# Latent chunks with the contraction outside, token rows spread over them, and three weight units of the second layer loaded in the first's end

## What was changed

The weights of the latents are laid out by rows of the contraction: 16 units of 128 x 576 in place of ten of 128 x 1024, and the 64 rotary columns are loaded once. TensorE takes row after row and adds each into five banks. In the rotary bank one set of 128 weight columns holds the high and the low part side by side, so that it takes two matmuls a row; ScalarE and VectorE join the two halves at the end. The input arrives in nine parts, the first two of one row. The column sums move into the query latents, and the loads of the token rows for the input norm, and their squares, get another order. Three `bin` units (positions 50 to 52 of the second layer's list) leave the ring and get a place of their own, loaded among the `wo` units. The four residual loads share a semaphore.

```diff
@@ -84,15 +84,28 @@
 FREQS = ROPE // 2
 TW = TAB // TAB_PARTS
 XQ_UNITS, XQ_CH = 4, 4
-XK_UNITS, XK_CH = 8, 2
+XK_PARTS = (0, 1, 2, 4, 6, 8, 10, 12, 14, KD)
+XK_UNITS = len(XK_PARTS) - 1
+CKV_W = LORA + ROPE
 SQ_RING = 2
 SQUARES = [("xw", i) for i in range(4)] + [("xs", i) for i in range(2 * TT)]
-SQUARES_AFTER = {7: 2, 9: 2, 11: 1, 13: 1, 16: 1, 18: 1, 25: 1, 26: 1, 29: 1, 31: 1}
-SQUARED_AT_LATENT = {1: 2, 2: 4, 3: 5}
+SQUARES_AFTER = {13: 2, 17: 2, 21: 2, 26: 1, 27: 1, 31: 1, 32: 1, 35: 1, 37: 1}
+SQUARED_AT_KEY = {15: 2}
+SQUARED_AT_CQ = {1: 6}
 SQUARED_AT_GATE = {0: 8, 2: 10, 4: 12}
-XK_AFTER = {0: (0, 1, 2, 3), 1: (4, 5, 6, 7)}
+XK_AFTER = {0: 0, 1: 1, 2: 2, 4: 3, 5: 4, 6: 5, 8: 6, 10: 7, 12: 8}
 EARLY_AFTER = (12, 15, 18, 21, 24, 27)
-XQ_AFTER = {8: (0, 1), 9: (2, 3)}
+ONCE_AFTER = (14, 20, 26)
+ONCE_AT, ONCE = 50, len(ONCE_AFTER)
+XQ_AFTER = {9: (0,), 10: (1,), 11: (2,), 13: (3,)}
+XQ_SPLIT = {10: 0, 11: 1, 12: 2, 14: 3}
+INPUTS = []
+for k in range(KD):
+    if k in XK_PARTS:
+        INPUTS.append(("xk", XK_PARTS.index(k)))
+    if k in XQ_SPLIT:
+        INPUTS.append(("xq", XQ_SPLIT[k]))
+KRX, KRU, KRD = 1, 2, 3
 F_X, F_K, F_C = 0, 1, 2
 
 
...
@@ -240,7 +263,8 @@
             at_x1, ("k_hi", [P, 2, S], F32R), ("k_lo", [P, 2, S], F32R), ("k_tok", [P, TT, A_GRP * NOPE], F32),
             ("prob", [P, 2, 2, S], F32))
         assert end <= at_t
-        xkv, end = place(at_x1, ("xkv", [P, KD, WIN], F32))
+        xkv, raw_once, end = place(at_x1, ("xkv", [P, KD, WIN], F32), ("raw_once", [P, ONCE, UW], F32))
+        assert end <= at_t
 
         c_hi, c_lo, at_th = place(at_t, ("c_hi", [P, KL, S], F32R), ("c_lo", [P, KL, S], F32R))
         cq_sq, at_sq = place(at_th, ("cq_sq", [P, KL, WIN], F32))
...
@@ -252,7 +276,7 @@
             ("diag", [P, TT, P], F32), ("cos_t", [P, TAB], F32),
             ("sin_t", [P, TAB], F32))
         cq, of, at_s = place(at_cq, ("cq", [P, KL, 2 * WIN], F32R), ("of", [P, 2, WIN], F32))
-        sq_c, _ = place(at_cq, ("sq_c", [P, 2, S], F32))
+        sq_c, _ = place(at_x, ("sq_c", [P, KL, S], F32))
         kr_tok, q_raw, q_sq, q_g, rt1, rt2, rot, heads, end = place(
             at_s, ("kr_tok", [P, TT, P], F32), ("q_raw", [P, Q_RING, WIN], F32),
             ("q_sq", [P, Q_RING, WIN], F32), ("q_g", [P, Q_RING, WIN], F32), ("rt1", [P, WIN], F32), ("rt2", [P, WIN], F32),
...
@@ -363,10 +388,14 @@
             return bank[2 + t] if g == 0 else bank[7 * (1 - t % 2)]
 
         def latent_bank(j):
-            return bank[j % KL]
+            return bank[j]
...
+        rope_bank, sums_bank, tables_bank = bank[KL], bank[5], bank[2:6]
 
         def out_bank(n):
 
+            if n < N_PH:
+                return bank[6 + n % 2]
             if n in gates_at:
                 return bank[(gates_at.index(n) + 1) % 2]
             if n in queries_at:
@@ -393,7 +422,9 @@
 
         def plain(u):
 
-            n = u % RING
+            if ONCE_AT <= u < ONCE_AT + ONCE:
+                return raw_once[:, u - ONCE_AT, :]
+            n = turn_of(u) % RING
             if n < RING_B:
                 return raw_b[:, n, :]
             slot = plan.slot[last_a(n - RING_B)]
...
+            def load_once(n):
+
+                sp.wait_ge(s_pv, A_HEADS)
+                name, i = plan.plain[ONCE_AT + n]
+                sp.dma_start(plain(ONCE_AT + n), io[name][i]).then_inc(s_once, 16)
+
+            def load_plain(v):
+
+                if v >= RING:
+                    sp.wait_ge(s_used_b, unit_of(v - RING) + 1)
+                elif v >= RING_B:
+                    sp.wait_ge(s_used, used(last_a(v - RING_B)))
+                elif v < 3:
+                    sp.wait_ge(s_of, (6, 11, 16)[v])
+                elif v == 3:
                     sp.wait_ge(s_cql, KL)
-                elif u == 4:
+                elif v == 4:
                     sp.wait_ge(s_sc, 2 * A_HEADS)
-                elif u == 7:
+                elif v == 7:
...
@@ -513,12 +544,18 @@
                 before = plan.before[r]
                 if before is not None:
                     sp.wait_ge(s_used, used(before))
-                sp.dma_start(raw(r, UW), io[name][i]).then_inc(ld[plan.slot[r]], 16)
-                for n in XK_AFTER.get(r, ()):
-                    sp.dma_start(xk_raw[:, XK_CH * n:XK_CH * n + XK_CH, :], io["xk"][n]).then_inc(ld_b[n], 16)
-                if (name, i) == ("ckv", 2):
+                width = CKV_W if name == "ckv" else UW
+                sp.dma_start(raw(r, width), io[name][i]).then_inc(ld[plan.slot[r]], 16)
+                if r == 0:
+                    sp.dma_start(gains[:, :], io["gains"]).then_inc(s_gains, 16)
+                if r in XK_AFTER:
+                    n = XK_AFTER[r]
+                    a, b = XK_PARTS[n:n + 2]
+                    sp.dma_start(xk_raw[:, a:b, :], io["xk"][a // 2][:, a % 2 * S:(a % 2 + b - a) * S]
+                                 ).then_inc(ld_b[n], 16)
+                if (name, i) == ("ckv", 5):
+                    sp.dma_start(pos_i[:, :], io["pos"]).then_inc(s_pos, 16)
                     sp.dma_start(cst[:, :], io["consts"]).then_inc(s_cst, 16)
-                    sp.dma_start(pos_i[:, :], io["pos"]).then_inc(s_pos, 16)
                 if (name, i) == ("ckv", 7):
                     sp.dma_start(masks_f[:, :], io["masks"]).then_inc(s_masks, 16)
                 for n in XQ_AFTER.get(r, ()):
@@ -537,10 +574,12 @@
                         residual(m)
                 if (name, i) == ("wo", RING_A):
                     load_plain(2)
+                if name == "wo" and i in ONCE_AFTER:
+                    load_once(ONCE_AFTER.index(i))
                 if name == "wo" and i in EARLY_AFTER:
                     load_plain(4 + EARLY_AFTER.index(i))
-            for u in range(RING_B, len(plan.plain)):
-                load_plain(u)
+            for v in range(RING_B, len(plan.plain) - ONCE):
+                load_plain(v)
             for g in range(NB):
                 sp.wait_ge(s_y, g + 1)
                 sp.dma_start(io["out"][:, g * S:(g + 1) * S], y[0:OWN, g, :]).then_inc(s_store, 16)
...
@@ -720,7 +759,8 @@
 
                 name, i = plan.src[r]
                 act.wait_ge(ld[plan.slot[r]], plan.loads[r])
-                copy(high(r), raw(r, UW)).then_inc(s_hi, 1)
+                width = CKV_W if name == "ckv" else UW
+                copy(high(r)[:, 0:width], raw(r, width)).then_inc(s_hi, 1)
 
...
@@ -766,44 +807,43 @@
                     ins = copy(xq[:, 0, k, :], xq_raw[:, k, :], gains[:, G_A + k:G_A + k + 1])
                 ins.then_inc(s_xh, 1)
 
-            for r, inputs in XK_AFTER.items():
-                splits(r + 1)
-                for n in inputs:
-                    key_input_high(n)
-            splits(latent_unit(2, 1) + 1)
+            for k in range(KD):
+                splits(k + 1)
+                if k in XK_PARTS:
+                    key_input_high(XK_PARTS.index(k))
+                if k == 8:
+                    act.wait_ge(s_cst, 16)
+                    act.wait_ge(s_masks, 16)
+                    copy(ident_bf[:, :], ident)
+                    copy(heads[:, :], cst[:, C_HEAD:C_END])
+                    copy(mask_a[:, :, :], masks_f[:, 0:2 * S].rearrange("p (t s) -> p t s", t=2))
+                    copy(mask_b[:, :], masks_f[:, 2 * S:2 * S + WIN])
+                if k in XQ_SPLIT:
+                    query_input_high(XQ_SPLIT[k])
+                input_squares(SQUARED_AT_KEY.get(k, 0))
+            splits(unit("cq", 3))
+            input_squares(4)
+            splits(unit("cq", KL))
 
             def latents_high(j):
 
-                out_ready(N_CKV + j)
+                act.wait_ge(s_used, used(unit("ckv", KD - 1)))
                 copy(c_hi[:, j, :], latent_bank(j)[:, :], gains[:, G_KVA + j:G_KVA + j + 1]).then_inc(s_ch, 1)
-                if j >= 2:
-                    act.wait_ge(s_sum, j - 1)
-                square(sq_c[:, j % 2, :], latent_bank(j)[:, :]).then_inc(s_sqc, 1)
-
-            latents_high(0)
-            latents_high(1)
-            splits(latent_unit(3, 1) + 1)
-
-            act.wait_ge(s_cst, 16)
-            act.wait_ge(s_masks, 16)
-            copy(ident_bf[:, :], ident)
-            copy(heads[:, :], cst[:, C_HEAD:C_END])
-            copy(mask_a[:, :, :], masks_f[:, 0:2 * S].rearrange("p (t s) -> p t s", t=2))
-            copy(mask_b[:, :], masks_f[:, 2 * S:2 * S + WIN])
-            for j in range(1, KL):
-                if j > 1:
-                    latents_high(j)
-                splits(end_ckv(j))
-                input_squares(SQUARED_AT_LATENT[j])
-                if j == 1:
-                    query_input_high(0)
-                if j == 2:
-                    for n in range(1, XQ_UNITS):
-                        query_input_high(n)
-            out_ready(N_KR)
-            square(kr_sq[0:ROPE, :], latent_bank(KL)[0:ROPE, :]).then_inc(s_krsq, 1)
-            splits(end_ckv(KL))
-            input_squares(6)
```

(199 more changed lines are left out.)

54 lines of the change are left out of this document (18 added, 36 removed).

## The computation

```python
def mla_mixer(h, cos, sin, w_in, g_qa, w_q_up, g_kva, w_kv_up, g_qn, g_kn, w_o):
    proj = h @ w_in
    c_q, c_kv, k_rope, gate = jnp.split(
        proj, [MLA_Q_LORA, MLA_Q_LORA + MLA_KV_LORA, MLA_Q_LORA + MLA_KV_LORA + MLA_ROPE], axis=-1)
    q = (rms_norm(c_q, g_qa) @ w_q_up).reshape(B, S, MLA_HEADS, MLA_QK)
    kv = (rms_norm(c_kv, g_kva) @ w_kv_up).reshape(B, S, MLA_HEADS, MLA_NOPE + MLA_V)
    ...
    return (o * jax.nn.silu(gate)) @ w_o

def reference(x, positions, a_norm, a_w_in, ...):
    x = x + mla_mixer(rms_norm(x, a_norm), cos_a, sin_a, a_w_in, ...)
    k_band, v_band = shared_kv(x, kv_norm, kv_w, kv_k_head_norm, cos_b, sin_b)
    x = x + swa_mixer(rms_norm(x, b_norm), k_band, v_band, cos_b, sin_b, b_w_in, b_q_head_norm, b_sinks, b_w_o)
    return x
```

## The kernel as it stood

| | before |
|---|---|
| time, median of 3 runs | 632.35 us (630.94 to 651.3) |
| profiled execution, its own time | 629.86 us |
| its span, slowest core | 628.0 us (cores 621.8 to 628.0) |
| TensorE busy | 600.4 us (96%) |
| VectorE / ScalarE / GpSimd busy | 335.6 / 323.5 / 164.0 us |
| HBM read | 131.35 MB, 210 GB/s over the span |
| granted TensorE clock, core 0 / core 5, share of full speed | 0.982 / 1.000 |

### Its profile

One profiled execution on the slowest core, in us unless ns is written; L12 is line 12 of the kernel. 1 busy time (PEld: TensorE's weight loads), 2 busy tenths in 40 slices (PEclk: granted clock), 3 DMA queues, 4 the chain that ended last, 5 costly groups with the idle time before them and its releaser, 6 DMA issues.

```text
span 628.0 us, 9103 instructions; the slowest of 8 cores (621.8 to 628.0 us)
## 1 busy us (share of the span) xinstructions
PE 600.4 (96%) x3452; PEld 464.4 (74%) x3452; DVE 335.6 (53%) x628; ACT 323.5 (52%) x633; POOL 164.0 (26%) x193
## 2 busy tenths in 40 slices
PE   2899999999999998999999998999999999999997
PEld 2688899999999876888888887999963333444532
DVE  4744466698789755645645745656620334732111
ACT  5656567887787736655646545657620213332100
POOL 0382000032112462740921912334330112100000
PEclk9999999999999999999999999999999999998888
DMA  8995498966777330203212134799899999999994
GB/s 242 331 314 169 137 297 234 306 206 201 212 213 206 122 115 2 68 0 102 68 38 97 34 79 127 217 299 306 267 323 337 338 310 313 351 338 314 343 329 132
DMA packets 36940, 132.48 MB, mean 211 GB/s; under 512 B 4128, under 2 KB 4384, under 8 KB 36896
## 3 DMA queue, kind: packets, MB, share of 16 engines
q1 hardware_dynamic: 36896, 131.89, 67.2%
HBM read 131.35 MB, written 0.52 MB: 210 GB/s over the span
## 4 chain that ended last, share of the span: by engine, by line
PE 85%; DVE 6%; ACT 4%; DMA 2%; issue 1%; SPq 1%; DVEq 0%; ACTq 0%
PE bank L1685 21%; PE bank L2047 13%; PE bank L1689 10%; PE bank L1706 8%; PE bank L1708 7%; PE bank L1707 7%; PE bank L2032 4%; DMA xk_raw<-in_xk 2%; PE bank L2036 2%; PE bank L1948 2%; PE bank L1907 1%; DVE kr_l L1118 1%; DVE k_lo L1118 1%; PE bank L1910 1%; ACT k_hi L709 1%
## 5 line engine op out<-in xcount | busy, mean ns | idle before, releaser
L1118 DVE TENSOR_TENSOR low_a<-raw_a,high_a 128x1024 fp32r<-128x1024 f32 x104 | 133.2, 1298 | 60.8 <-ACT high_a L709 59.9
L709 ACT ACTIVATE high_a<-raw_a 128x1024 fp32r<-128x1024 f32 x110 | 114.1, 1056 | 38.0 <-DMA raw_a<-in_wo 22.2
L1685 PE MATMUL bank<-xq,high_a 128*128 128x384 f32 x320 | 93.7, 361 | 0.0
L1689 PE MATMUL bank<-xq,low_a 128*128 128x192 f32 x320 | 77.5, 252 | 0.0
L1685 PE MATMUL bank<-qn,high_a 128*128 128x384 f32 x256 | 74.5, 361 | 0.2
L1689 PE MATMUL bank<-qn,low_a 128*128 128x192 f32 x256 | 62.1, 252 | 1.0 <-DVE qn L1118 1.0
L1689 PEld LDWEIGHTS bank<-xq,low_a 128*128 128x128 f32 x320 | 60.9, 191 | 0.0
L1685 PEld LDWEIGHTS bank<-xq,high_a 128*128 128x128 f32 x320 | 59.7, 188 | 0.2 <-issue 0.2
L604 POOL TENSOR_TENSOR q_sql<-q_sq,q_sqh 128x192 fp32r<-128x192 f32 x24 | 18.8, 784 | 127.8 <-ACT q_sqh L714 127.8
L1706 PE MATMUL bank<-high_a,c_hi 128*128 128x512 f32 x128 | 50.8, 397 | 1.1 <-DVE kr_l L1118 1.0
L1708 PE MATMUL bank<-high_a,c_lo 128*128 128x512 f32 x128 | 50.0, 391 | 0.0
(11 more groups left out here) (276 smaller groups left out, 1199.3 us busy)
## 6 DMA issues: line engine op xcount, KB each, us to landing
raw_c<-in_bin SPq DMA_DIRECT2D x34, 512.0 KB, 9.5
raw_a<-in_gate SPq DMA_DIRECT2D x32, 512.0 KB, 4.5
raw_a<-in_wo SPq DMA_DIRECT2D x32, 512.0 KB, 6.4
raw_b<-in_bin SPq DMA_DIRECT2D x30, 512.0 KB, 9.4
raw_c<-in_wob SPq DMA_DIRECT2D x20, 512.0 KB, 18.2
raw_a<-in_qup SPq DMA_DIRECT2D x12, 512.0 KB, 4.6
raw_b<-in_wob SPq DMA_DIRECT2D x12, 512.0 KB, 18.8
raw_a<-in_ckv SPq DMA_DIRECT2D x10, 512.0 KB, 12.0
```

What stands on the lines that cost most here:

```text
L709: return nc.scalar.activation(dst, src, ACT.Copy)
L1118: return nc.vector.tensor_tensor(dst, src, high.bitcast(F32), ALU.subtract)
L1685: return nc.tensor.matmul(dst[:, 0:2 * WIN].rearrange("p (a w) -> p a w", a=2), w_hi[:, cols], both, start=first, stop=last)
L1689: return nc.tensor.matmul(dst[:, 0:WIN], w_lo[:, cols], highs, start=False, stop=False)
```

## On the chip

Faster: a run takes 1.3% less time than it did.

| | before | after |
|---|---|---|
| times, us | 630.94, 632.35 (and 651.3, 651.63) | 622.67, 622.72, 623.93, 625.19 |
| median, without the two in brackets | 631.65 | 623.33 |
| ratio of after to before, 95% interval | | 0.9873 [0.9829, 0.9917] |
| profiled execution, its own time | 629.86 us | 622.72 us |
| its span, slowest core (mean of 8 cores) | 628.0 (624.6) us | 620.9 (618.1) us |

The two runs of before near 651 us were in a slower state of the chip, which runs of most kernels here met too, and all medians and ratios in this document leave such runs out. The ratio says 1.3% less time, 8 us. Timed again on another chip, in the same rounds as one of the experiments, the changed kernel gave 0.9888 [0.9863, 0.9912].

The account below looks back on a forecast made before the run. TensorE was taken to bound the kernel where the change acts. 632.35 us less 10.9 us in the head plus 2 us of stalls, with plus 1 and minus 1 us for the loads, gave about 623; predicted 622.5 us, range 616.5 to 628.5.

Parts of the forecast that it names:

- The mechanism: Start of the latents: first row needs about 0.65 MB, not 1.1 MB or more; start at 7 to 8 us, almost no supply idle.
- The 13.3 us of idle time: Latent phase before the change: TensorE waiting for low parts of the key input, put down to its 14.97 us transfer.
- the head: Up to the query latents: their equivalent start moves from 73.59 to 62.7 us, 10.9 us gained.
- 2 us of stalls: Query latents: all four latents end at once, ScalarE has 4.7 us of copies and squares; 2 us given back.
- the 3.7 us of saved rotary matmuls: Rotary chunk of the latents: a third of its matmuls dropped, 224 in place of 240, 3.7 us less.
- plus 1 and minus 1 us for the three loads: Three units loaded once take 1.6 MB off the tail, into a stretch with nearly full DMA: plus 1 and minus 1 us.
- the rest carry through: After the query latents: TensorE is nearly always busy downstream, so the rest of the gain reaches the end.
- The strongest counter-case: ScalarE's burst stalls TensorE by 6 us, extra loads delay first-layer output weights, the transfer-bound tail doesn't move: about 634 us.

Follow-up runs that it names:

- the third rotary matmul: Changed kernel with a third matmul in each row of the rotary chunk, into a bank nobody reads, 240 latent matmuls as before: 620.15 us, 0.9881; repeated 620.32 us, 0.9877.
- two latents taken earlier: Changed kernel, but ScalarE and VectorE take the first two latents ahead of the split of the fourth query-latent weight unit: 622.11 us, ratio 0.9852.

## Review

### Why the prediction was right and where it was wrong

**The mechanism is the one foretold, and it is two things.** The main cause of the measured 1.3% is that TensorE gets going earlier on the latents. Before, its first matmul waited for an input part and a weight unit of 512 KB each, with three more input parts in the queue right behind, and for the low part that VectorE makes of the input; after, it needs a part of 256 KB, a unit of 288 KB and only the high parts, which ScalarE makes first. The first matmul starts at 7.3 us and not at 11.4, on the mean of 8 cores. After that TensorE met waits of 0 to 1.6 us a core before and 0 to 1.2 us after: a row of 0.56 MB feeds 14 matmuls of 0.23 us, 3.2 us of work. The 13.3 us of idle time that the prediction took from core 0 hold the 11.7 us ahead of the first matmul; on the same core it is 7.2 us after. The second thing is three weight units fewer to bring at the transfer-bound end. Everything but these three loads gave a ratio of 0.9886 on its own, the three loads alone on the kernel before 0.9956. That the 16 matmuls fewer are not what brings the time is shown: with them put back it stayed at 0.9877. Which part of the reordering brings the earlier start, the smaller first transfers, the wait for high parts alone or the row order, was not tried apart; before, taking a whole chunk over all 16 rows first had cost core 0 one wait of 1.6 us.

**The time was right, the sum behind it was not.** 622.5 us was forecast and 623.33 us measured, a gain of 9.9 us against 8 us by the ratio. That the two times lie within 1 us is partly luck: the head, the stretch up to the tables, brought less than its terms, and the three loads brought more than theirs.

**The step that failed: the head, 10.9 us gained and 2 us of stalls given back.** That is 8.9 us at the tables. Measured on the mean of 8 cores were 5.0 us in one profile of the changed kernel and 7.7 in another. Both terms were mis-sized.

The gain up to the end of the latents, with the four groups of column sums set at the same place, was 9.3 us: the query latents start 12.7 us earlier, of which 3.4 us are the sums that moved behind that point. The prediction let the latents end at 59.5 us, and the query latents start at 60.6. It priced every matmul at 0.23 us, but on core 7 the first eight of the first row took 3.55 us, 0.44 each (the first six of the kernel before were as slow, on core 0), and 1.2 us of waits followed.

The stalls: the stretch from the query latents to the tables takes 17.5 us with the moved sums and no wait. It took 21.8 us in the one profile and 19.2 in the other: 4.3 and 1.8 us of loss. On core 7 of the first, ScalarE sat 5.9 us on the transfer of a query weight unit, then did a split, two squares and another split, and only then the latents. TensorE waited 2.4 us for the squares there (up to 2.8 on another core), and its clock read 0.51, 1.2 GHz, over the next 5 us. The price of such a wait is not its length: on this core the stretch took 23.3 us, 5.8 more than without a wait, 2.4 of them the wait and 3.4 the clock. So the 3.7 us of saved rotary matmuls, booked as full gain, became a wait on the slowest core: with the 16 matmuls put back the kernel took 620.3 us against 621.8 in the same rounds. The Trainium skill ("TensorE: Matmul & The Clock Gate", What's actually happening) calls the lower clock the default state, which activity releases. The traces fit that only in part. The clock fell to half behind waits of 0.2 to 2.8 us with column sums after them; on other cores it stayed at 1.00 behind waits of 0.5 to 1.1 us, and wherever the third rotary matmul had removed the wait; and with two latents taken earlier it fell behind the sums on a core that had not waited at all. What tips it is open.

**The second term mis-sized: plus 1 and minus 1 us for the three loads.** In the changed kernel's profile the output projection took 3.3 us more than before and the last stretch 4.2 us less. With the three units in the ring again these were 1.3 us more and 1.4 us longer, so that the loads cost 2.0 us and save 5.6. The prediction had said rightly that the loads go into a stretch that is nearly full; there TensorE waited 1.6 to 3.7 us for low parts of weights, before 1.1 us on one core and nothing on the others. The chain of waits of the changed kernel, core 7, shows one such place:

```profile
410.64 8.93 DMA raw_a<-in_wo
419.61 0.94 issue
420.98 0.59 POOL acc L728
421.57 2.32 POOL low_a L661
```

A late transfer (8.93 us against a median of 6.2) meets a split that GpSimd does in 2.32 us. The prediction named the transfer-bound end but priced its relief at 1 us. Six cores of the kernel before, those with a full clock to the end, waited 3.1 to 4.3 us for output weights, and 1.6 MB less to bring there is 4.8 us at the 326 GB/s measured: the last stretch took 34.5 us with the loads and 40.1 without.

**Does the rest carry through?** The prediction said that the head's gain reaches the end. It does with the single loads: from the loads alone to the whole change the tables start 6.1 us earlier and the mean span is 5.8 us shorter. It doesn't fully without them: from before to the kernel with the three units back in the ring the tables start 7.9 us earlier and the mean span is 5.8 us shorter, 4.9 us against the six cores of before that kept their full clock (two ran their end at 0.81). The Trainium skill ("HBM Reference", Specifications) has about 358 GB/s for each core of a pair; in the changed kernel the windows from 460 to 600 us show 323 to 339 GB/s at a DMA share of 0.99 to 1.01, below it.

**The other side.** The strongest counter-case, 634 us, needed both a stall of 6 us and a last stretch that doesn't move. The stall was real, 2 to 4 us on the mean of the cores and 5.8 us with its clock on the worst; but the last stretch did move.

### What to carry to other kernels

When a stage starts on transfers, make the first of them small and let each arriving row feed all of its work at once, here 14 matmuls, and look what the next stage needs then: chunks that all end together put their follow-up work in one place, behind whatever the other engines wait for there. Saved TensorE work is a gain only where TensorE is the last to arrive; a short wait on one of eight cores can cost its length again in clock, and the slowest core is the time. When an idle time of two kernels is compared, look whether both rows hold the time ahead of the first instruction. Before moving loads out of a full stretch, price both ends: 1.6 MB cost 2.0 and 2.3 us where it went and saved 5.6 and 3.5 us where it left (on the changed kernel and on the kernel before).

### What the runs showed of the hardware that was not expected

- The changed kernel showed the wait before the sums on all eight cores in one profile and on five in another (tables at 82.4 and 79.7 us on the mean). The first of the two has both a wait of 0.4 us followed by a lower clock (core 5, 0.83 from 65 to 75 us) and a wait of 1.1 us with the clock at 1.00 (core 2). With two latents taken earlier the clock fell on core 0 behind 16 matmuls of the sums with no wait at all (0.78 from 65 to 70 us, 0.87 from 70 to 75). What decides it was not tried.
- The kernel before took 626.9 to 629.6 us on the chips of the later experiments and 630.8 to 632.4 us on the earlier ones, while the changed kernel went from 623.3 to 621.8 us. So absolute times of different experiments can't be set against each other; the ratios can.
- In the profile of before on the first chip cores 0 and 1 ran from 570 us on at a clock of 0.81, while cores 2 and 3 of the same die read 1.00 up to 620 us. No profile of the changed kernel shows it. Why is open.
